# A hybrid attention and pooling layer on eight cores: engine orders computed by a list scheduler, with a choice of two engines for copies and additions

**Trace summary.** How to read it: one execution, slowest core, us unless ns; L and a number is a source line. 1 busy time by engine, 2 the same in 40 slices (tenths; PEclk the granted TensorE clock), 3 DMA queues, 4 the chain that set the end, 5 groups by cost and what they waited for, 6 DMA issues and landing times.

```text
span 1184.8 us, 14840 instructions; the slowest of 8 cores (1180.4 to 1184.8 us)
## 1 busy us (share of the span) xinstructions
PE 1001.0 (84%) x5855; PEld 460.8 (39%) x5966; DVE 545.4 (46%) x959; ACT 426.5 (36%) x612; POOL 207.3 (17%) x176
## 2 busy tenths in 40 slices
PE   1345776966537799999999989999999999999998
PEld 0122323433213344444444434444444444444443
DVE  2537646544428577666342678222342213412144
ACT  3445666855327766665222333211001110011100
POOL 0012221233363411111231424100000000000000
PEclk9977977988769999999999999999999999999999
DMA  9980220000004392120925830632105221012034
GB/s 255 280 212 0 89 36 1 28 1 1 1 0 62 61 202 69 57 70 23 244 88 198 176 55 1 99 53 36 18 1 80 36 41 31 1 20 48 5 116 169
DMA packets 31975, 87.81 MB, mean 74 GB/s; under 512 B 2080, under 2 KB 7200, under 8 KB 29600
## 3 DMA queue, kind: packets, MB, share of 16 engines
q0 software_dynamic: 17920, 31.16, 17.1%
q1 hardware_dynamic: 13984, 55.68, 14.0%
HBM read 109.61 MB, written 8.39 MB: 100 GB/s over the span
## 4 chain that ended last, share of the span: by engine, by line
PE 69%; DVE 13%; ACT 6%; DMA 5%; POOL 4%; issue 3%; SPq 0%; DVEq 0%; POOLq 0%; ACTq 0%
PE psall L965 24%; PE psall L721 15%; PE psall L979 13%; PE psall L431 4%; POOL sab L656 4%; PE psall L589 3%; PE psall L559 3%; PE psall L626 2%; PE psall L902 2%; DMA xstb<-xT 2%; DMA m1f<-mod 2%; DVE tmp L931 2%; DVE h2T L933 1%; DVE vb L438 1%; DVE ta L441 1%
## 5 line engine op out<-in xcount | busy, mean ns | idle before, releaser
L965 PE MATMUL psall<-h2T,wu 128*128 128x512 bf16 x1379 | 303.0, 379 | 2.3 <-DVE actT L969 0.8
L965 PEld LDWEIGHTS psall<-h2T,wu 128*128 128x128 bf16 x1408 | 137.7, 98 | 167.0 <-DVE actT L969 1.3
L968 ACT ACTIVATE sil<-psall 128x512 f32<-128x512 f32 x88 | 52.5, 597 | 349.2 <-PE psall L965 342.1
L562 ACT ACTIVATE pT<-psall 128x1024 bf16<-128x1024 f32 x160 | 159.1, 1018 | 30.9 <-PE psall L559 30.9
L969 DVE TENSOR_TENSOR actT<-psall,sil 128x512 bf16<-128x512 f32 x88 | 60.8, 692 | 233.1 <-PE psall L965 232.9
L979 PE MATMUL psall<-actT,wd 128*128 128x512 bf16 x690 | 151.7, 379 | 0.7
L721 PE MATMUL psall<-hT,cw 128*128 128x512 bf16 x491 | 117.2, 379 | 1.9 <-issue 1.3
L982 DVE SCALAR_TENSOR_TENSOR xacc<-psall,dotc,xacc 128x512 f32<-128x512 f32 x96 | 72.1, 751 | 80.0 <-PE psall L979 78.5
L979 PEld LDWEIGHTS psall<-actT,wd 128*128 128x128 bf16 x704 | 68.9, 98 | 83.1
L589 PE MATMUL psall<-Vaug,pT 128*128 128x65 bf16 x768 | 48.6, 199 | 57.2 <-DVE qT L605 52.0
L422 POOL TENSOR_TENSOR qT<-ta,sroot 128x512 bf16<-128x512 f32 x32 | 44.2, 1382 | 176.7 <-DVE ta L420 167.8
(11 more groups left out here) (143 smaller groups left out, 1176.4 us busy)
## 6 DMA issues: line engine op xcount, KB each, us to landing
stg<-mod SPq DMA_DIRECT2D x32, 512.0 KB, 3.8
wu<-w_up_p POOLq DMA_DIRECT2D x22, 512.0 KB, 5.1
m1f<-mod SPq DMA_DIRECT2D x8, 1024.0 KB, 18.7
xacc<-xT SPq DMA_DIRECT2D x4, 2048.0 KB, 10.5
out<-xacc SPq DMA_DIRECT2D x32, 256.0 KB, 2.0
cw<-w_c POOLq DMA_DIRECT2D x8, 768.0 KB, 24.5
xsta<-xT SPq DMA_DIRECT2D x2, 2048.0 KB, 19.0
wd<-w_down POOLq DMA_DIRECT2D x2, 1792.0 KB, 15.4
```

Source lines behind the costliest of these rows:

```text
L562: T.op("act", lambda e: e.activation(out=pT[pslot][:].rearrange("p a b -> p (a b)"), in_=psall[:, sp * 1024:(sp + 1) * 1024], func=AF.Exp, ...
L965: T.op("pe", lambda e, k=k, ab=ab: e.matmul(ps[bs + ab], lhsT=wu[us][:, ab, k, :], rhs=h2T[:, k, cc * 512:(cc + 1) * 512], start=(k == 0), ...
L968: T.op("act", lambda e: e.activation(out=sil[si][:], in_=ps[bs], func=AF.Silu), reads=[PS(bs)], writes=[slk])
```

**Starting point.**

- time, median of 3 runs: 1187.35 us (1186.92 to 1188.22)
- the profiled execution's own time: 1186.37 us
- its span, slowest core (all cores): 1184.8 us (1180.4 to 1184.8)
- granted TensorE clock, cores: 0.935 to 0.953
- busy: TensorE matmul: 1001.0 us (84%)
- busy: weight loads / VectorE / ScalarE / GpSimd: 460.8 / 545.4 / 426.5 / 207.3 us

**Task.**

```python
# x (4, 4096, 1024), ctx (4, 256, 1024); 16 heads of 64, 4 kv heads; D_FF 2816; one layer
mod_x = silu(c) @ mod_w + mod_b                      # six vectors of 1024 per batch row
mod_c = silu(c_ctx) @ mod_w + mod_b
hc = modulate(rms_norm(ctx, norm1_g), csh1, csc1)    # context keys and values
kc = rms_norm(heads(hc @ w_k), k_norm_g); vc = heads(hc @ w_v)
h = modulate(rms_norm(x, norm1_g), sh1, sc1)
proj = h @ w_in                                      # q | k | v | pooling channels | gate logits
q = axial_rope(rms_norm(heads(proj[q]), q_norm_g))
k = axial_rope(rms_norm(heads(proj[k]), k_norm_g))
attn = window_attention(q, k, v, kc, vc, sink)       # keys within 128 tokens, and all 256 of the context
p = multiscale_pool(proj[pool], pool_w, pool_scale) @ w_pool_proj    # windows 2, 4, 8, 16, minus identity
ga, gp = sigmoid(gate_logits + gate_b)
x = x + g1 * ((ga * (attn @ w_attn_proj) + gp * p) @ w_out)
h2 = modulate(rms_norm(x, norm2_g), sh2, sc2)
a, b = split(h2 @ w_up)
x = x + g2 * ((silu(a) * b) @ w_down)
```

**Modification.** The helper no longer emits at once. It keeps all operations with what they depend on and an estimated duration; matmuls that accumulate into one bank form one group. A greedy list scheduler at the end of the build simulates the five engines and one wire for the DMAs, and gives each engine its order: at each step, of the groups that are ready on an engine, the one with the lowest number (its place in the source). In the attention units the attention pieces get a number lowered by 400, so that they go ahead of fillers. Groups of three kinds no longer have a fixed engine; the scheduler takes the one on which they begin first: multiplications and additions on VectorE or GpSimd; PSUM copies and the norms' squares and modulation on ScalarE or VectorE. Waits that follow from other waits are left out, and a head group's product signals once and not four times.

Three things change by hand: the eight blocks of the modulation weights are loaded at once, behind chunk 0 and ahead of the halo (four before, and four as buffers came free); the halo's and the context's norms are recorded after chunk 0's modulation; chunk 2 and the pooling weights are loaded earlier, and the norms' later scratch tiles lie elsewhere.

```diff
-    def op(self, eng, fn, reads=(), writes=(), dma=None, inc=True):
+    def op(self, eng, fn, reads=(), writes=(), dma=None, inc=True, cost=None, alts=None, nbytes=0):
...
+    def schedule(self):
...
+        def cost(g, e):
+            ops = self.groups[g]
+            if ops[0].alts:
+                return ops[0].alts[e][1]
+            return sum(o.cost for o in ops)
...
+        for _ in range(ng):
+            best = None
+            for e in self.ENG:
+                if not ready[e]:
+                    continue
+                now = [g for g in ready[e] if rt[g] <= free[e]]
+                if now:
+                    g = min(now, key=lambda x: pr[x])
+                    t = free[e]
+                else:
+                    g = min(ready[e], key=lambda x: (rt[x], pr[x]))
+                    t = rt[g]
+                c = cost(g, e)
+                key = (t, pr[g], c)
+                if best is None or key < best[0]:
+                    best = (key, e, g, t, c)
+            _k, e, g, t, c = best
...
+            free[e] = t + c
...
+            done = t + c + (0.22 if e == "pe" else 0.1)
+            near = t + c + (0.0 if e == "pe" else 0.06)
+            if ops[0].dma is not None:
+                wire = max(wire, t + c) + ops[0].nbytes / 290000.0
+                done = near = wire + 2.0
...
-    m1f = [T.tile(OQ + i * 8192, [128, 8, 2, 128], F32, "m1f%d" % i) for i in range(4)]
+    m1f = [T.tile((OQ, OQ + 8192, OQ + 16384, OQ + 24576, kb(183.75), kb(191.75), kb(159.75), kb(147.75))[i], [128, 8, 2, 128], F32, "m1f%d" % i)
+           for i in range(8)]
...
+    def tt_any(out, in0, in1, op, reads, writes, cp, cd):
+        f = lambda e: e.tensor_tensor(out=out, in0=in0, in1=in1, op=op)
+        T.op(None, None, reads=reads, writes=writes, alts={"dve": (f, cd), "pool": (f, cp)})
+
+    def copy_any(out, in_, reads, writes, ca, cd):
+        T.op(None, None, reads=reads, writes=writes, alts={
+            "act": (lambda e: e.activation(out=out, in_=in_, func=AF.Copy), ca),
+            "dve": (lambda e: e.tensor_copy(out=out, in_=in_), cd)})
...
     load_x(0, "a")
-    for fb in range(4):
+    for fb in range(8):
         load_m1(fb)
-    load_x(4, "h")
...
-    for fb in range(4):
+    for fb in range(8):
         mod_block(fb)
...
-        mod_block(fb + 4)
         n0.mod(fb)
+    load_x(4, "h")
...
     load_x(1, "b")
     load_rope(1)
+    load_x(2, "a")
+    load_rope(2)
...
-        T.op("pool", lambda e: e.tensor_tensor(out=dst, in0=sc["t"][:, :n], in1=sc["sroot"][:, :n], op=ALU.mult),
-             reads=[tk, sr], writes=dkeys)
+        tt_any(dst, sc["t"][:, :n], sc["sroot"][:, :n], ALU.mult, [tk, sr], dkeys, 0.1 + n / 420, 0.12 + n / 900)
...
-            T.op("pool", lambda e, nx=nx, cur=cur, lo=lo, d=d: e.tensor_tensor(
-                out=nx[:, lo:528], in0=cur[:, lo:528], in1=cur[:, lo - d:528 - d], op=ALU.add), reads=ck, writes=nk)
+            tt_any(nx[:, lo:528], cur[:, lo:528], cur[:, lo - d:528 - d], ALU.add, ck, nk, 1.35, 0.7)
...
-        s[0](); f[0](); s[1](); p0(); f[1](); s[2](); p1(); f[2](); s[3](); f[3](); ptail(); s[4]()
+        for i, seg in enumerate(((s[0],), (f[0],), (s[1], p0), (f[1],), (s[2], p1), (f[2],), (s[3],), (f[3],), (ptail, s[4]))):
+            T.bias = -ABIAS if i % 2 == 0 else 0
+            for g in seg:
+                g()
+        T.bias = 0
```

More of the change, by code:

```diff
@@ L27, with __init__ @@
 KB = 1024
+ABIAS = 400
+class Op:
+    __slots__ = ("idx", "eng", "fn", "dma", "inc", "cost", "deps", "alts", "nbytes", "grp", "ev", "waits")
+    def __init__(self, idx, eng, fn, dma, inc, cost, alts, nbytes):
+        self.idx, self.eng, self.fn, self.dma, self.inc, self.cost, self.alts, self.nbytes = idx, eng, fn, dma, inc, cost, alts, nbytes
+        self.deps = set()
+        self.grp = None
+        self.ev = None
+        self.waits = []
 class Trk:
     ENG = ("pe", "act", "dve", "pool", "sp")
+    COST = {"pe": 0.22, "act": 0.6, "dve": 0.69, "pool": 1.3, "sp": 0.4}
     def __init__(self, nc):
         self.nc = nc
-        self.streams = {e: [] for e in self.ENG}
-        self.cnt = {e: 0 for e in self.ENG}
-        self.seen = {e: {} for e in self.ENG}
+        self.ops = []
+        self.groups = []
+        self.open = {}
         self.state = {}
         self.by_tile = {}
-        self.dma_cnt = {}
         self.sem_handles = {}
@@ L43, in __init__ @@
         self.olds = {}
+        self.dead = set()
+        self.order = {e: [] for e in self.ENG}
+        self.finals = []
+        self.prio = []
+        self.bias = 0
     def tile(self, off, shape, dtype, name):
@@ L57, in sem, with _st @@
         return self.sem_handles[name]
-    def _st(self, k, add):
+    def _st(self, k, deps):
+        assert k[0] not in self.dead, k
         st = self.state.get(k)
         if st is None:
-            st = {"w": None, "r": {}}
+            st = {"w": None, "r": []}
             self.state[k] = st
@@ L68, in _st @@
                     if s2["w"] is not None:
-                        add(*s2["w"])
-                    for s, v in s2["r"].items():
-                        add(s, v)
-        return st
-    def op(self, eng, fn, reads=(), writes=(), dma=None, inc=True):
[L75 to L79, removed]
+                        deps.add(s2["w"])
+                    deps.update(s2["r"])
+        return st
+    def op(self, eng, fn, reads=(), writes=(), dma=None, inc=True, cost=None, alts=None, nbytes=0):
+        if alts is not None:
+            eng = None
+        o = Op(len(self.ops), eng, fn, dma, inc, self.COST[eng] if cost is None and eng else cost, alts, nbytes)
+        if dma is not None and eng == "pool":
+            o.cost = 0.9
+        self.ops.append(o)
+        deps = o.deps
@@ L81, in op @@
         for k in reads:
-            st = self._st(k, add)
+            st = self._st(k, deps)
             if st["w"] is not None:
-                add(*st["w"])
+                deps.add(st["w"])
             if k[0] == "ps":
-                for s, v in st["r"].items():
-                    add(s, v)
+                deps.update(st["r"])
         for k in writes:
-            st = self._st(k, add)
+            st = self._st(k, deps)
             if st["w"] is not None:
-                add(*st["w"])
@@ L92, in op @@
[L92 to L112, removed]
@@ L113, in op @@
-        self.streams[eng].append((waits, fn, incr, dma is not None))
+                deps.add(st["w"])
+            deps.update(st["r"])
+        deps.discard(o.idx)
         for k in reads:
-            st = self.state[k]
-            if st["r"].get(ev[0], 0) < ev[1]:
-                st["r"][ev[0]] = ev[1]
+            self.state[k]["r"].append(o.idx)
         for k in writes:
             st = self.state[k]
-            st["w"] = ev
-            st["r"] = {}
-        return ev
-    def final_wait(self, eng, sems):
-        waits = [(s, self.dma_cnt[s]) for s in sems]
-        self.streams[eng].append((waits, None, None, False))
+            st["w"] = o.idx
+            st["r"] = []
@@ new lines, in op, with engines @@
+        g = self.open.pop(eng, None) if eng else None
+        if g is None:
+            g = len(self.groups)
+            self.groups.append([])
+            self.prio.append(g + self.bias)
+        self.groups[g].append(o)
+        o.grp = g
+        if not inc:
+            self.open[eng] = g
+        return o
+    def final_wait(self, eng, sems):
+        self.finals.append((eng, sems))
+    def schedule(self):
+        assert not self.open
+        ng = len(self.groups)
+        preds = [set() for _ in range(ng)]
+        succ = [[] for _ in range(ng)]
+        for g, ops in enumerate(self.groups):
+            for o in ops:
+                for d in o.deps:
+                    h = self.ops[d].grp
+                    if h != g:
+                        preds[g].add(h)
+            for h in preds[g]:
+                succ[h].append(g)
+        left = [len(p) for p in preds]
+        rt = [0.0] * ng
+        fin = [0.0] * ng
+        ready = {e: [] for e in self.ENG}
+        free = {e: 0.0 for e in self.ENG}
+        wire = 0.0
+        def engines(g):
+            o = self.groups[g][0]
+            return tuple(o.alts) if o.alts else (o.eng,)
+        def cost(g, e):
[3 more added lines that the diff above has]
+            return sum(o.cost for o in ops)
+        pr = self.prio
+        for g in range(ng):
+            if left[g] == 0:
+                for e in engines(g):
+                    ready[e].append(g)
+        glob = []
+        for _ in range(ng):
[15 more added lines that the diff above has]
+            _k, e, g, t, c = best
+            for e2 in engines(g):
+                ready[e2].remove(g)
+            free[e] = t + c
+            ops = self.groups[g]
+            if ops[0].alts:
+                ops[0].eng, ops[0].fn = e, ops[0].alts[e][0]
+            done = t + c + (0.22 if e == "pe" else 0.1)
[3 more added lines that the diff above has]
```

(145 more changed lines are left out.)

47 lines of the change are left out of this document (17 added, 30 removed).

**Outcome.** Run time went down by 6.1%.

The changed kernel takes 1114.37 us (1113.71 to 1115.12), against 1187.13 us for the kernel before in the same comparison: a ratio of 0.9387, 95% interval 0.9371 to 0.9404, so 73 us less. In some executions, whatever the kernel, one half of the chip (cores 0 to 3 or 4 to 7) is granted a lower clock and ends some per cent later; they are left out of the times given. The profiled execution took 1113.71 us; its slowest core is core 6.

The account below looks back on a forecast made before the run. TensorE was taken as full from 420 us on, and before that as held up by the order of work. Gains of 57 + 18 + 4 + 10 = 89 us gave about 1098, taken as 1102 us; range 1068 to 1150.

Parts of the forecast that it names:

- main mechanism: 160 to 372 us: attention passes the pooling additions holding up VectorE's qT copy; VectorE takes some additions and qT multiplications; 57 us.
- The rival: From 420 us, static orders from estimated durations put late operations ahead of ready ones; near 1195 us; slower 0.10.
- the sum: Gains ahead of 420 us: 57 + 18 + 4 + 10 = 89 us, so about 1098 us.
- misjudged durations: Allowance on the whole kernel's time: about 1098 us from the terms was taken as 1102.
- The start: Up to 160 us: 18 us from 60 to 160 us, and 10 us from loading eight modulation blocks at once.
- The attention stretch: 160 to 372 us shortened from 212 to 155 us, gaining 57; 372 to 420 us gaining 4.
- The step that failed: At the start, eight blocks at once put chunk 0's first projection near 55 us, not 71; 10 us counted.

**Why the prediction was right, and where its terms were not.**

**What the outcome is due to.** The kernel became 73 us faster (1187.1 to 1114.4 us) because the list scheduler's order keeps TensorE from waiting in the attention stretch. The main cause is one block in VectorE's order: at four places its operations for the pooling branch waited for GpSimd's additions, and behind them stood the copy of qT for which TensorE waited, 52.0 us in all between 160 and 372 us; after the change 2.1 us. With nothing but those chains spread over more slots of the hand-made order, the kernel takes 1143.3 us, 43.8 us less. With the new order and every operation on its old engine it takes 1095.7 us, 91.3 us less. The other 47.5 us are thus not that block, if the two add up. They come from other placements, together with the loads made by hand, the waits left out and the single signal of a head group's product; no run takes these apart.

The time between marks of the work, each read from the first or last matmul of a line on the slowest core of the profiled execution (us):

| stretch | before | changed | new order, old engines | changed, no choice between VectorE and GpSimd | changed, loads as before | chains spread | choice alone |
|---|---|---|---|---|---|---|---|
| start to first score | 155.3 | 150.8 | 143.5 | 139.7 | 148.7 | 153.7 | 143.2 |
| first score to end of the merge | 500.4 | 434.8 | 428.5 | 435.9 | 428.4 | 459.1 | 476.5 |
| end of the merge to the feed-forward part | 68.3 | 65.6 | 63.1 | 63.0 | 65.6 | 68.4 | 77.8 |
| feed-forward part to the end | 460.8 | 461.0 | 459.8 | 459.8 | 461.0 | 460.8 | 461.0 |

**Direction, range and main mechanism: right.** The forecast was 1102 us, between 1068 and 1150; 1114.4 came. That nearly all the room lay ahead of 420 us held: the feed-forward part took 460.8 us before and 461.0 after, and the stretch between merge and feed-forward part, which was counted at nothing, gained 2.7 us. That attention was held up by VectorE's queue behind the pooling additions held too, as the 43.8 us show that spreading the chains alone brought. The rival, by which an order laid out from estimated durations puts late operations ahead of ready ones in the full part of the kernel and ends near 1195 us, did not come: from 420 us on TensorE was idle for 16 us before and for 7 after.

**Why the sum came near.** It gave 89 us and took off 4 for misjudged durations; 73 came. The start brought 23.5 us less than its 28, and attention 4.6 and the stretch behind it 2.7 us more than theirs. That it missed by 12 us and not by 23.5 is luck: the other terms happened to err the other way. Nor does the 91.3 us that the new order brought with the old engines confirm the 89, since the sum took the choice of engine for a help, and it took 18.7 us back.

**The attention stretch: near.** It was given 57 us for 160 to 372 us and 4 us for what follows to 420 us. From the first score to the end of the merge the kernel gained 500.4 - 434.8 = 65.6 us.

**The start: wrong, and the largest error.** The sum counted 18 us for 60 to 160 us and 10 us for the earlier loads of the modulation weights. Together they brought 155.3 - 150.8 = 4.5 us up to the first score (somewhat more in work done: at 160 us TensorE had 522 weight loads behind it, and 488 before). The step that failed took the first projection of chunk 0 to start at 71 us before; that was a later piece of the chain, and the first one started at 53.0 us. With the eight blocks loaded at once it starts at 50.6 us. Then TensorE stands idle from 59 to 78 us, since chunk 1 comes at 73 us and the halo at 77 us: the DMA engines are busy all of the first 78 us in both kernels (mean share 1.00), so the bytes to be loaded set this stretch, and an order of loads only moves the gap. With the hand-made loads and placements taken back, the rest of the change kept, the kernel takes 1105.2 us, so they cost 9.2 us: in the profiled executions 2.1 us ahead of the first score, though chunk 0's first projection then starts at 75.0 us, and 6.4 us in the stretch behind it. The changed kernel's one wait of 6.2 us for the first merge weights doesn't occur there, but it doesn't with the hand-made loads and every operation on its old engine either; that it is the same time was not tested.

**The choice of engine: counted as a gain, it is a loss beside the new order.** The mechanism named two helps, the order and work given from GpSimd to VectorE. In the source's order the choice alone does help: 1160.1 us, 27 us less, since the additions that hold up the copy of qT end sooner. Beside the new order, where that block is gone, it costs 18.7 us: with all choices taken back the kernel takes 1095.7 us and not 1114.4. Part of the reason stands in the durations. The scheduler prices a multiplication of 128x512 on VectorE at 0.66 us, whatever GpSimd does. The eight multiplications of chunk 0 by the root, on VectorE alone in the kernel before:

```profile
19.26 4.91 DVE L300 TENSOR_TENSOR xsta<-xsta,rs 128x512 f32<-128x512 f32 x8 [15.73 <-ACT rs L295]
```

and split over two engines in the changed kernel, first VectorE, then GpSimd:

```profile
19.09 6.29 DVE L347 TENSOR_TENSOR xsta<-xsta,rs 128x512 f32<-128x512 f32 x5
```

```profile
18.85 4.78 POOL L347 TENSOR_TENSOR xsta<-xsta,rs 128x512 f32<-128x512 f32 x3 [14.82 <-ACT rs L418]
```

Eight on one engine end after 4.9 us; five and three on two engines end after 6.5 us, and the five took 1.74 us each at the median. The help makes the whole slower. With only the choice between VectorE and GpSimd taken back the slowest cores take 1098.4 to 1099.1 us and not 1112.2 to 1113.5, so it is about 14 us of the loss. By the marks 11.1 us of it lie ahead of the first score, where the norms are made (150.8 against 139.7 us), and 2.6 between merge and feed-forward part, where the last norm is. In the run with the choice alone that last stretch grew by 9.5 us (68.3 to 77.8). That the longer durations make up all of this was not shown.

**What to carry to other kernels.**

In a kernel of in-order engines, look for the engine that is idle while a ready operation stands behind a waiting one in its queue; here one such place, repeated four times, was worth 43.8 us, and a few lines that place the chains anew removed it without a scheduler. A list scheduler found more (91.3 us with the engines fixed). Try its order with the engines fixed beside the one with the choice; durations measured while both engines run might make the choice pay, but that was not tried, nor was the new order with both the old engines and the old loads. Price early loads by when all the data that the next stage needs has landed, not by when the first of it has.

**What the runs showed of the hardware.**

VectorE's operations on SBUF can take two to three times as long while GpSimd works, and GpSimd's get longer too. In the kernel with the choice alone, GpSimd makes 31 of the 32 products `tmp`, and VectorE the modulation of each (min/median/max ns, first and last start):

```profile
L1022 DVE TENSOR_SCALAR h2T<-tmp,dotc x32: 534/1476/1490, 649.2 to 713.7; 128x512 bf16<-128x512 f32 x32
L325 POOL TENSOR_TENSOR tmp<-xacc,rt x31: 1252/1444/1710, 647.9 to 712.0; 128x512 f32<-128x512 f32 x31
```

In the kernel before, with 16 products on each engine:

```profile
L933 DVE TENSOR_SCALAR h2T<-tmp,dotc x32: 532/544/1376, 677.7 to 739.5; 128x512 bf16<-128x512 f32 x32
L931 DVE TENSOR_TENSOR tmp<-xacc,rt x16: 692/1102/1757, 677.0 to 737.3; 128x512 f32<-128x512 f32 x16
```

The modulation takes 0.54 us at the median there and 1.48 us beside a busy GpSimd; a product takes 0.69 us at best and up to 1.76 us, and on GpSimd 1.25 to 1.77 us. The Trainium skill, page "SBUF — State Buffer", section "SBUF: two separate sides", states that VectorE and GpSimd share a pair of ports as an exclusive lock, taken for a whole instruction, by a VectorE operation in a two-port mode or one with two SBUF inputs beside a GpSimd operation that reads SBUF, and that the other blocks meanwhile. The traces agree with it: both the one-input modulation and the two-input product lengthen by 0.9 to 1.1 us, which is what the rest of a GpSimd operation of 1.3 to 1.8 us, begun earlier, can take. Where VectorE's product began first, it kept its 0.69 us, and GpSimd's took 1.77 us, as here in the kernel before:

```profile
677.02 0.69 DVE L931 TENSOR_TENSOR tmp<-xacc,rt 128x512 f32<-128x512 f32 x1 [1.18 <-ACT rt L920]
677.07 1.77 POOL L931 TENSOR_TENSOR tmp<-xacc,rt 128x512 f32<-128x512 f32 x1 [4.49 <-ACT rt L920]
```

That the modulation runs in a two-port mode, the traces don't say. Operations of VectorE that read PSUM kept their durations: the update of `xacc` behind the output projection, which stands among these products, took 0.74 to 0.75 us for each of its 32 in all three kernels, and `vb` 749 ns at the mean before and 742 after.
